# Attention stage of a hybrid decoder step: order of transposes, products with v and copies within a step

## The chip, the cores and the metric

One core of a Trainium2 chip runs the whole program in one launch. The metric is the device time of that launch in microseconds (us), as the median over runs. Lower is better. TensorE is called PE, VectorE DVE, ScalarE ACT, and SyncE, which issues the DMAs, SP.

## What is computed

One inference step of two layers over 544 tokens: 512 of a prompt and 8 sequences with 4 new tokens each. A layer has two feed-forward blocks, a token mixing with three groups of heads (dilated softmax attention, a gated recurrence, an mLSTM), and an input embedding. All is float32. The change touches the attention group only (6 heads of 64, three window and dilation settings, merged by their softmax denominators):

```python
def _dilated_prompt(q, k, v, window, dil):
    ...
    s = jnp.einsum('bnqrhd,bnkrhd->bnrhqk', qb, kb).astype(jnp.float32) * (Dh ** -0.5)
    ...
    s = jnp.where(valid, s, NEG)
    m = jnp.max(s, axis=-1)
    p = jnp.where(valid, jnp.exp(s - m[..., None]), 0.0)
    den = jnp.sum(p, axis=-1)
    num = jnp.einsum('bnrhqk,bnkrhd->bnqrhd', p, vb.astype(jnp.float32))
...
def _combine(parts):
    M = functools.reduce(jnp.maximum, [m for _, m, _ in parts])
    num = sum(nm * jnp.exp(m - M)[..., None] for nm, m, _ in parts)
    den = sum(d * jnp.exp(m - M) for _, m, d in parts)
    return num / den[..., None]
```

The kernel computes the three settings as one softmax: the mask holds, for each query and key, the logarithm of the number of settings in which the key is seen.

## The kernel before

The program is written by hand for each engine; an engine works through its own list of instructions in order, and semaphores (counters named `..._ready`, `..._done`, `used`, `lo`) order the engines against each other. When an instruction at the head of an engine's list waits, everything behind it on that engine waits too. Nothing reorders the lists: what stands first in the code runs first.

The large products (feed-forward, input and output projection) run as three passes of a split float32 product (high by high, low by high, high by low), with weights that SP loads in chunks into `raw`, ACT rounds into `wh` (`split`, L1071), and DVE completes by `wl` (`weight_lo`, L1462).

The attention stage is the loop `for i in range(STEPS_A)` with 15 steps (0 to 14). It stands once on each engine: on PE in `mix_tensor` (L935), on ACT in `mix_scalar` (L1275), on DVE in its mixing function (L1877). The prompt's work is cut into 12 pairs: pair j has three pairs of heads times four blocks of 128 queries, j // 4 is the pair of heads and j % 4 the block of queries, which sees j % 4 + 1 blocks of 128 keys. Pairs 3, 7 and 11 are therefore the longest and 0, 4 and 8 the shortest. A pair has two units u = 2j and 2j + 1, one for each head. For a pair these things happen, one after the other:

- PE `scores(j)` (L833): q times k into PSUM banks 0 and 1.
- DVE `row_max` (L1864) adds the mask and finds the maximum of each row, `exp_bias` (L1867) makes the exponent's bias.
- ACT exponent (L1280) in place in `pp`, with the row sums.
- DVE reciprocal (L1883) and normalising (`by_sum`, L1870). It signals `p_done` (the order calls it probs_ready).
- PE `turn(j)` (L845): the transposes of `pp` into banks 4 and 5. Its second condition is that ACT has copied what was there.
- ACT copies them to `ptp` (L1307; two buffers, pair by pair), and signals `pt_ready` (probs_token_major).
- PE `values(j)` (L857): the products with v into bank 6. It waits for both copies of the pair, and for DVE to have copied the result of pair j-1 out of bank 6 (`o_ready`, attention_out_ready). values(0) also waits for the third group rstd (`gr_ready`, ACT L1159).
- DVE copies the result from bank 6 into `z` (L1926) and signals `o_ready`. In DVE's list this stands in step j + 2, behind the row maxima of that step.

In step 1 ACT also computes two group rstds (`group_rstd`, L1158 and L1159), and in step 2 it rounds two tiles (`early_hi`, L1163). DVE completes them in step 2 (`early_lo`, L1628) and then makes one `weight_lo` (L1462), both ahead of its copy from bank 6.

Between these lie pieces of two other jobs. From step 3 on, `fill` (L822) is half a tile of the output projection of the other groups: 15 products of 272 columns into bank 7, evacuated by ACT (L1296). And at fixed steps the attention of the 8 sample sequences over their cache: `sample_scores` (L885, L891, steps 2, 3, 5, 7), transposes (L902, steps 5, 11), `sample_values` (L919, L925, steps 8, 10, 12, 13) and `sample_out` (L932), with DVE's and ACT's parts. The cache blocks are loaded by SP (L504) into `kv`, each as soon as the PE step that used its place is over. At the end of step 3 and 7 DVE reduces the sample scores (L1864 on `psm`).

Of the kernel before, what the change touches and what calls it, by code (L numbers as in the profile page):

```python
# [29 lines left out]
P = 128  # L30
# [69 lines left out]
PAIRS = 12  # L100
# [62 lines left out]
def build(nc, I, O):  # L163
    x_in, weights, par, rgw, consts, pe_in = I["x"], I["weights"], I["par"], I["rgw"], I["consts"], I["pe"]
    ctx = ExitStack()
    with ctx:
# [97 lines left out]
        ptp = [place(f"ptp_{i}", [P, 2, 4, P], at=a)[0] for i, a in enumerate((a_e, a_sq))]  # L264
# [137 lines left out]
        pt_done = signal("probs_transposed", 24)  # L402
# [120 lines left out]
        def _(pe):  # L523
# [125 lines left out]
            def mix_tensor(pe, L):  # L649
# [199 lines left out]
                def values(j):  # L849
                    c, qb = j // 4, j % 4  # L850
                    pe.wait_ge(pt_ready.sem, pt_ready.at(L, 2 * j + 2))
                    if j:
                        pe.wait_ge(o_ready.sem, o_ready.at(L, j))
                    for kb in range(qb + 1):
                        for p, r in enumerate(half_rows):
                            h = 2 * c + p
                            ins = pe.matmul(psum[r, 6, 0:P], vt[:, kb, h * HD:(h + 1) * HD],  # L857
                                            ptp[j % 2][:, p, kb, :], start=(kb == 0), stop=(kb == qb))
                    ins.then_inc(o_done.sem, 1)
# [75 lines left out]
                for i in range(STEPS_A):  # L935
                    if i < PAIRS:
                        scores(i)
                    if i == 0:
                        for n in range(6):
                            turn_v(n)  # L940
                    if i == 1:
                        pe.wait_ge(tm_ready.sem, tm_ready.at(L, 11))
                        for c, t in enumerate((T(1), T(3))):
                            group_mean(t, blk, [z2[:, ZQC + c]], 4 + c)
                    if i == 2:
                        pe.wait_ge(gr_ready.sem, gr_ready.at(L, 3))
                    if 2 <= i < PAIRS + 2:
                        values(i - 2)
                    if i >= FILL_STEP:
                        fill(i - FILL_STEP, 7)  # L950
                    if 1 <= i < PAIRS + 1:
                        turn(i - 1)
                    for g in range(2):
                        if i == S_OUT[g]:
                            sample_out(g)
                    for g in range(2):
                        if i == S_TURN[g]:
                            sample_turn(g)
                    for g in range(2):
                        if i == S_KA[g]:  # L960
                            sample_scores(g, 0)
                        if i == S_KB[g]:
                            sample_scores(g, 1)
                        if i == S_VA[g]:
                            sample_values(g, 0)
                        if i == S_VB[g]:
                            sample_values(g, 1)
# [94 lines left out]
        def _(act):  # L1062
# [130 lines left out]
            def mix_scalar(L):  # L1193
# [79 lines left out]


                for i in range(STEPS_A):  # L1275
                    if i < PAIRS:
                        n = (i % 4 + 1) * P
                        for u in (2 * i, 2 * i + 1):
                            act.wait_ge(mx_ready.sem, mx_ready.at(L, u + 1))
                            act.activation(pp[:, u % 4, 0:n], pp[:, u % 4, 0:n], ACT.Exp, scale=SCALE,  # L1280
                                           bias=stat[:, u % 4, 1:2],
                                           accum_out=stat[:, u % 4, 2:3]).then_inc(e_ready.sem, 1)
                    if i == 1:
                        for c in range(2):
                            group_rstd(L, 2 + c, z2[:, ZOC + c], T(1 + 2 * c), HD)
                    if i == 2:
                        for c in range(2):
                            early_hi(L, 3 + c)
                    if i >= FILL_STEP:
                        u = i - FILL_STEP  # L1290
                        d, h = u // 2, u % 2
                        if h:
                            act.wait_ge(used.sem, used.at(L, X_OB + d + 1))
                        else:
                            act.wait_ge(fill_done.sem, fill_done.at(L, d + 1))
                        act.copy(Y_OUT[d][:, h, :], psum[:, 7, 0:HALF]).then_inc(fill_ready.sem, 1)  # L1296
                        if h and d < 5:
                            split(G + d + RING)
                    if 1 <= i < PAIRS + 1:
                        j = i - 1  # L1300
                        n = j % 4 + 1
                        if j >= 2:
                            act.wait_ge(o_done.sem, o_done.at(L, j - 1))
                        for p in range(2):
                            u = 2 * j + p
                            act.wait_ge(pt_done.sem, pt_done.at(L, u + 1))
                            act.copy(ptp[j % 2][:, p, 0:n, :],  # L1307
                                     psum[:, 4 + p, 0:n * P].rearrange("p (k n) -> p k n", n=P)) \
                               .then_inc(pt_ready.sem, 1)
                    if i == 0:  # L1310
                        act.wait_ge(mk_ready.sem, mk_ready.at(L, 1))
                        act.activation(sample_counts[:], sample_counts[:], ACT.Ln).then_inc(ml_ready.sem, 1)
                    for g in range(2):
                        if i == S_MAX[g]:
                            act.wait_ge(smx_ready.sem, smx_ready.at(L, g + 1))
                            act.activation(ps_[:, :], ps_[:, :], ACT.Exp, scale=SCALE, bias=stat[:, 4, 1:2],
                                           accum_out=stat[:, 4, 2:3]).then_inc(se_ready.sem, 1)
                        if i == S_TURN[g]:
                            for q in range(2):
                                act.wait_ge(spt_done.sem, spt_done.at(L, 2 * g + q + 1))  # L1320
                                if g:
                                    act.wait_ge(kv_used.sem, kv_used.at(L, 6))
                                src = psum[:, 2 + q, :].rearrange("p (k n) -> p k n", n=P)
                                if q == 0:
                                    act.copy(pts[:, 0:4, :], src).then_inc(spt_ready.sem, 1)
                                else:
                                    act.copy(pts[:, 4:7, :], src[:, 0:3, :])
                                    act.copy(pts[0:KEYS_NEW, 7, :], src[0:KEYS_NEW, 3, :]).then_inc(spt_ready.sem, 1)
# [949 lines left out]
```

## Time and profile before

| | us |
|---|---|
| median of 3 runs | 2484.63 |
| the runs | 2484.63, 6365.06, 2481.05 |
| the profiled execution, its own time | 2484.82 |
| its span, first to last instruction | 2483.1 |
| PE busy with matmuls in the span | 2380.8 |
| DVE busy | 1184.6 |
| ACT busy | 827.2 |

The attention stage runs twice: in layer 0 from about 636 to 734 us of the span, in layer 1 about 1229 us later. A time from the span is not a time from the runs: the span leaves out some 1.7 us around the first and the last instruction. Busy PE time is modelled at the ends of matmuls, so idle time in front of an instruction, with what it waited for, says more than the busy share.

### The profile page before, as it was taken

To read this page: it belongs to the slowest core of one execution; us is meant where nothing else is said; L and a number is where in the kernel's file an instruction comes from. 1 tells how busy PE (TensorE), PEld (TensorE's weight loads), DVE (VectorE), ACT (ScalarE), POOL (GpSimd) and SP (SyncE) were. 2 spreads that over 40 slices of the span, in tenths; PEclk is the share of its full clock that TensorE was granted. 3 is DMA by queue.
4 is the path that set the end of the run, shared out by engine and by line. 5 is a ranking of instruction groups with operands and counts; after the bars stand their busy time and mean duration, and the time that the engine had idled before them with its cause. 6 is when DMAs were issued, how large, how long until landed. Compare 5 with 4: busy or idle time off the path is not lost.

```text
span 2483.1 us, 43107 instructions
## 1 busy us (share of the span) xinstructions
PE 2380.8 (96%) x18938; PEld 2288.9 (92%) x18938; DVE 1184.6 (48%) x1949; ACT 827.2 (33%) x1333; POOL 9.3 (0%) x18
## 2 busy tenths in 40 slices
PE   7999999999898999999999999999998989999996
PEld 6999999998678999999889999999985789999996
DVE  4333424764547333324663333356655573333356
ACT  4222223341335222223552222244315442222243
POOL 0000000000000000000000000000000000000000
PEclk9999999999899999999999999999999999999998
DMA  3222223221652322322222222223217422223321
GB/s 142 87 88 89 90 102 89 83 91 36 235 203 68 96 90 85 102 95 87 84 76 85 93 84 94 94 78 94 74 56 287 155 77 85 84 90 100 99 86 53
DMA packets 74467, 247.44 MB, mean 100 GB/s; under 512 B 14424, under 2 KB 16736, under 8 KB 74336
## 3 DMA queue, kind: packets, MB, share of 16 engines
q1 hardware_dynamic: 74336, 245.59, 29.4%
q8 instruction: 95, 1.56, 0.3%
q14 instruction: 36, 0.29, 0.0%
HBM read 238.68 MB, written 6.88 MB: 99 GB/s over the span
## 4 chain that ended last, share of the span: by engine, by line
PE 89%; DVE 6%; ACT 3%; DMA 1%; issue 1%; SPq 0%; DVEq 0%; ACTq 0%
PE psum L529 71%; PE psum L546 8%; PE psum L822 2%; DVE wl L1462 1%; DMA raw<-in_weights 1%; DVE x L1489 1%; PE psum L885 1%; PE psum L919 1%; ACT wh L1071 1%; PE psum L857 1%; PE psum L690 0%; PE psum L833 0%; DVE xl L1481 0%; PE psum L677 0%; PE psum L645 0%
## 5 line engine op out<-in xcount | busy, mean ns | idle before, releaser
L529 PE MATMUL psum<-xh,wh 128*128 128x272 f32 x3472 | 728.8, 291 | 12.4 <-DVE wl L1462 8.1
L1071 ACT CAST wh<-raw 128x1024 fp32r<-128x1024 f32 (+2 forms) x364 | 374.0, 1028 | 1092.6 <-PE psum L529 958.1
L529 PE MATMUL psum<-xh,wl 128*128 128x272 f32 x3472 | 723.6, 290 | 0.0
L529 PE MATMUL psum<-xl,wh 128*128 128x272 f32 x3472 | 721.6, 290 | 0.0
L1462 DVE TENSOR_TENSOR wl<-raw,wh 128x1024 fp32r<-128x1024 f32 (+2 forms) x364 | 436.2, 1199 | 288.4 <-ACT wh L1071 287.8
L529 PEld LDWEIGHTS psum<-xh,wh 128*128 128x128 f32 x3472 | 551.2, 190 | 17.1 <-DVE wl L1462 8.1
L529 PEld LDWEIGHTS psum<-xl,wh 128*128 128x128 f32 x3472 | 551.0, 190 | 0.0
L529 PEld LDWEIGHTS psum<-xh,wl 128*128 128x128 f32 x3472 | 547.7, 191 | 0.0
L529 PE MATMUL psum<-hh,wl 128*128 128x272 f32 x1232 | 255.0, 288 | 0.0
L529 PE MATMUL psum<-hh,wh 128*128 128x272 f32 x1232 | 254.7, 288 | 0.0
L529 PE MATMUL psum<-hl,wh 128*128 128x272 f32 x1232 | 254.0, 288 | 0.0
L1520 DVE TENSOR_TENSOR act_out<-act_out,psum 128x544 f32<-128x544 f32 x88 | 63.5, 721 | 285.4 <-PE psum L529 284.9
L529 PEld LDWEIGHTS psum<-hh,wh 128*128 128x128 f32 x1232 | 193.8, 188 | 0.0
L529 PEld LDWEIGHTS psum<-hl,wh 128*128 128x128 f32 x1232 | 193.6, 189 | 0.0
L529 PEld LDWEIGHTS psum<-hh,wl 128*128 128x128 f32 x1232 | 192.3, 189 | 0.0
L546 PE MATMUL psum<-xh,wh 128*128 128x272 f32 x464 | 144.3, 311 | 31.0 <-DVE xl L1481 12.9
L1516 DVE TENSOR_TENSOR act_out<-psum,r 128x544 f32<-128x544 f32 x88 | 63.7, 724 | 214.0 <-PE psum L529 184.7
L546 PE MATMUL psum<-xh,wl 128*128 128x272 f32 x464 | 138.9, 299 | 0.0
L546 PE MATMUL psum<-xl,wh 128*128 128x272 f32 x464 | 138.8, 299 | 0.0
L546 PEld LDWEIGHTS psum<-xh,wh 128*128 128x128 f32 x464 | 92.5, 199 | 38.2 <-DVE xl L1481 16.3
L1522 DVE TENSOR_TENSOR hl<-act_out,hh 128x544 fp32r<-128x544 f32 x88 | 63.8, 725 | 82.5 <-ACT hh L1116 82.5
L546 PEld LDWEIGHTS psum<-xl,wh 128*128 128x128 f32 x464 | 92.9, 200 | 0.2
(261 smaller groups left out, 2181.9 us busy)
## 6 DMA issues: line engine op xcount, KB each, us to landing
raw<-in_weights SPq DMA_DIRECT2D x340, 512.0 KB, 3.5
kv<-in_kc SPq DMA_DIRECT2D x32, 672.0 KB, 8.0
kv<-in_vc SPq DMA_DIRECT2D x32, 672.0 KB, 6.7
raw<-in_weights SPq DMA_DIRECT2D x16, 320.0 KB, 4.4
raw<-in_weights SPq DMA_DIRECT2D x8, 384.0 KB, 5.0
x<-in_x SPq DMA_DIRECT2D x4, 544.0 KB, 7.3
out_x<-x SPq DMA_DIRECT2D x8, 272.0 KB, 2.1
out_v<-z SPq DMA_DIRECT2D x2, 816.0 KB, 4.3
```

Of the source, the lines that this page charges most:

```text
L529: ins = pe.matmul(T(t)[:, h, :], w, r[:, h, :], start=first and n == 0, stop=last and n == 2)
L546: ins = pe.matmul(T(t)[:, h, :], w, r[:, h, :], start=first and n == 0, stop=last and n == 2)
L822: ins = pe.matmul(psum[:, bank, 0:HALF], w, r, start=n == 0 and o == 0, stop=n == B_BLOCKS - 1 and o == 2)
L857: ins = pe.matmul(psum[r, 6, 0:P], vt[:, kb, h * HD:(h + 1) * HD], ptp[j % 2][:, p, kb, :], start=(kb == 0), stop=(kb == qb))
L885: ins = pe.matmul(psum[32 * j:32 * j + 32, bank, o:o + k1 - k0], qbd[:, 4 * g + j, c, :], kv[:, half, j, at:at + k1 - k0], start=(c == 0), ...
L919: ins = pe.matmul(psum[rr, 2, lo_ - kb * 384:hi_ - kb * 384], pts[:, kb, rr], kv[:, half, j, lo_ - half * KV_HALF:hi_ - half * KV_HALF], s ...
L1071: act.copy(wh[:, G % RING, 0:n], raw[:, G % 2, 0:n]).then_inc(hi.sem, 1)
L1462: ve.tensor_tensor(wl[:, G % RING, 0:n], raw[:, G % 2, 0:n], wh[:, G % RING, 0:n].bitcast(F32), ALU.subtract).then_inc(lo.sem, 1)
L1489: ve.tensor_tensor(x[:, k, h], x[:, k, h], y[k][:, h], ALU.add).then_inc(xn_ready.sem, 1)
L1516: ve.tensor_tensor(act_out[:, b], T(2 * b), r2[:], ALU.mult).then_inc(gate_ready.sem, 1)
L1520: ve.tensor_tensor(act_out[:, b], act_out[:, b], T(2 * b + 1), ALU.mult).then_inc(h_ready.sem, 1)
L1522: ve.tensor_tensor(hl[:, f], act_out[:, b], hh[:, f].bitcast(F32), ALU.subtract) \
```

## The change

On PE, `turn(i - 1)` moves from behind the fill to directly behind `scores(i)`, and the products with v, which in step i were those of pair i-2 and stood ahead of the fill, are now those of pair i-1 and stand behind it. The wait of values(0) for the third group rstd moves from step 2 to step 1. On ACT the copies of the transposes of pair i-1 move from behind the exponents, the evacuation of the fill and the weight rounding to the head of the step. DVE's and SP's lists stay as they are, and so do the numbers of all semaphores.

```diff
--- before.py
+++ after.py
@@ -942,14 +942,14 @@
                         pe.wait_ge(tm_ready.sem, tm_ready.at(L, 11))
                         for c, t in enumerate((T(1), T(3))):
                             group_mean(t, blk, [z2[:, ZQC + c]], 4 + c)
-                    if i == 2:
-                        pe.wait_ge(gr_ready.sem, gr_ready.at(L, 3))
-                    if 2 <= i < PAIRS + 2:
-                        values(i - 2)
+                    if 1 <= i < PAIRS + 1:
+                        turn(i - 1)
                     if i >= FILL_STEP:
                         fill(i - FILL_STEP, 7)
                     if 1 <= i < PAIRS + 1:
-                        turn(i - 1)
+                        if i == 1:
+                            pe.wait_ge(gr_ready.sem, gr_ready.at(L, 3))
+                        values(i - 1)
                     for g in range(2):
                         if i == S_OUT[g]:
                             sample_out(g)
@@ -1273,6 +1273,17 @@
 
 
                 for i in range(STEPS_A):
+                    if 1 <= i < PAIRS + 1:
+                        j = i - 1
+                        n = j % 4 + 1
+                        if j >= 2:
+                            act.wait_ge(o_done.sem, o_done.at(L, j - 1))
+                        for p in range(2):
+                            u = 2 * j + p
+                            act.wait_ge(pt_done.sem, pt_done.at(L, u + 1))
+                            act.copy(ptp[j % 2][:, p, 0:n, :],
+                                     psum[:, 4 + p, 0:n * P].rearrange("p (k n) -> p k n", n=P)) \
+                               .then_inc(pt_ready.sem, 1)
                     if i < PAIRS:
                         n = (i % 4 + 1) * P
                         for u in (2 * i, 2 * i + 1):
@@ -1296,17 +1307,6 @@
                         act.copy(Y_OUT[d][:, h, :], psum[:, 7, 0:HALF]).then_inc(fill_ready.sem, 1)
                         if h and d < 5:
                             split(G + d + RING)
-                    if 1 <= i < PAIRS + 1:
-                        j = i - 1
-                        n = j % 4 + 1
-                        if j >= 2:
-                            act.wait_ge(o_done.sem, o_done.at(L, j - 1))
-                        for p in range(2):
-                            u = 2 * j + p
-                            act.wait_ge(pt_done.sem, pt_done.at(L, u + 1))
-                            act.copy(ptp[j % 2][:, p, 0:n, :],
-                                     psum[:, 4 + p, 0:n * P].rearrange("p (k n) -> p k n", n=P)) \
-                               .then_inc(pt_ready.sem, 1)
                     if i == 0:
                         act.wait_ge(mk_ready.sem, mk_ready.at(L, 1))
                         act.activation(sample_counts[:], sample_counts[:], ACT.Ln).then_inc(ml_ready.sem, 1)
```

PE in steps 1 and 2 of layer 0, before (without a sign or with a minus) and now (without a sign or with a plus); L845 are transposes, L857 products with v, L833 scores of pair 2, L885 the first sample scores:

```order
 L845 MATMUL psum<-con,pp 128x128 [waits probs_ready]
+L857 MATMUL psum<-ptp_119,vt 64x128 [waits probs_token_major,group_rstd_ready]
+L857 MATMUL psum<-ptp_119,vt 64x128
 L833 MATMUL psum<-z 128x384 [waits row_max_ready]
 L833 MATMUL psum<-z 128x384
-L857 MATMUL psum<-ptp_119,vt 64x128 [waits probs_token_major,group_rstd_ready]
-L857 MATMUL psum<-ptp_119,vt 64x128
 L845 MATMUL psum<-con,pp 128x128 [waits probs_token_major,probs_ready]
 L845 MATMUL psum<-con,pp 128x128
 L845 MATMUL psum<-con,pp 128x128 [waits probs_token_major,probs_ready]
 L845 MATMUL psum<-con,pp 128x128
+L857 MATMUL psum<-ptp_120,vt 64x128 [waits attention_out_ready,probs_token_major]
```

values(0) moved ahead of scores(2), and values(1) (with attention_out_ready) from step 3 to the end of step 2, directly in front of the sample scores.

DVE in step 2 of layer 0, the same before and now (L1870 normalises pair 1, L1864 and L1867 are the row maxima and biases of pair 2, L1628 is early_lo, L1462 the lower part of a weight chunk, L1926 the copy of the result of pair 0):

```order
425 L1870 TENSOR_SCALAR pp<-pp,stat 128x256 [waits row_sum_inverse_ready] x2
426 L1864 ISA pp,stat<-psum,con 128x384 [waits scores_done,probs_transposed]
427 L1864 ISA stat 128x1
428 L1864 ISA pp,stat<-psum,con 128x384
429 L1864 ISA stat 128x1
430 L1867 TENSOR_SCALAR stat<-stat 128x1 [waits row_max_found] x2
431 L1628 TENSOR_TENSOR z_split<-z,z_split 128x544 [waits stage_input_hi_ready] x2
432 L1462 TENSOR_TENSOR wl<-raw,wh 128x640 [waits chunk_hi_ready]
433 L1926 COPY z<-psum 128x128 [waits attention_out_done]
```

Nothing moved here, but what PE waits for with attention_out_ready in step 2 is now the last of these rows.

PE at the head of step 4 of layer 0, first before, then now (L833 scores of pair 4, L822 the fill, L845 transposes of pair 3):

```order
1758 L833 MATMUL psum<-z 128x128 [waits row_max_ready]
1759 L833 MATMUL psum<-z 128x128
1760 L857 MATMUL psum<-ptp_119,vt 64x128 [waits attention_out_ready,probs_token_major]
1761 L857 MATMUL psum<-ptp_119,vt 64x128 x5
1762 L822 MATMUL psum<-z_split,wh 128x272 [waits early_half_ready]
```

and now:

```order
1760 L833 MATMUL psum<-z 128x128 [waits row_max_ready]
1761 L833 MATMUL psum<-z 128x128
1762 L845 MATMUL psum<-con,pp 128x128 [waits probs_token_major,probs_ready]
1763 L845 MATMUL psum<-con,pp 128x128 x3
1764 L845 MATMUL psum<-con,pp 128x128 [waits probs_token_major,probs_ready]
1765 L845 MATMUL psum<-con,pp 128x128 x3
1766 L822 MATMUL psum<-z_split,wh 128x272 [waits early_half_ready]
```

The transposes, which wait for the normalised probabilities of pair 3, stand directly behind the scores; the products with v and the fill that were between them are gone from there.

## Rows read from the trace of the kernel before

**Rows 1.** The page: busy time of PE, and the chain that ended last by engine.
```profile
PE 2380.8 (96%) x18938; PEld 2288.9 (92%) x18938; DVE 1184.6 (48%) x1949; ACT 827.2 (33%) x1333; POOL 9.3 (0%) x18
...
PE 89%; DVE 6%; ACT 3%; DMA 1%; issue 1%; SPq 0%; DVEq 0%; ACTq 0%
```

**Rows 2.** Waits of PE, 636 to 734 us: total, times, longest.
```profile
PE psum L857 <- ACT ptp L1307: 4.0, 3, 2.8
...
PE psum L845 <- DVE pp L1870: 1.2, 1, 1.2
```

**Rows 3.** Timeline of PE, layer 0, steps 2 to 7: start, duration, instruction, [idle before].
```profile
646.23 0.92 PE L833 MATMUL psum<-z 64*128 64x384 f32 x4 [0.48 <-DVE stat L1867]
649.95 0.44 PE L857 MATMUL psum<-ptp,vt 128*64 128x128 f32 x4 [2.80 <-ACT ptp L1307]
651.60 1.11 PE L845 MATMUL psum<-con,pp 128*128 128x128 f32 x4 [1.20 <-DVE pp L1870]
652.64 4.71 PE L885 MATMUL psum<-kv,qbd 128*32 128x456 f32 x24
...
664.52 0.49 PE L833 MATMUL psum<-z 64*128 64x128 f32 x4
...
670.41 1.09 PE L857 MATMUL psum<-ptp,vt 128*64 128x128 f32 x16 [0.99 <-ACT ptp L1307]
...
675.52 2.46 PE L885 MATMUL psum<-kv,qbd 128*32 128x456 f32 x24 [0.85 <-ACT pts L1328]
...
682.96 0.66 PE L857 MATMUL psum<-ptp,vt 128*64 128x128 f32 x8 [0.19 <-ACT ptp L1307]
```

**Rows 4.** Timeline of PE, layer 1, step 2.
```profile
1878.64 0.44 PE L857 MATMUL psum<-ptp,vt 128*64 128x128 f32 x4 [2.80 <-ACT ptp L1307]
...
1881.33 3.36 PE L885 MATMUL psum<-kv,qbd 128*32 128x456 f32 x24
```

**Rows 5.** Timeline of ACT, layer 0, steps 1 to 4.
```profile
646.00 0.51 ACT L1280 ACTIVATE pp<-pp,stat 128x256 f32<-128x256 f32 x1 [0.51 <-DVE stat L1867]
...
648.83 0.66 ACT L1159 ACTIVATE z<-z 128x544 f32<-128x544 f32 x1
649.39 0.41 ACT L1307 COPY ptp<-psum 128x128 f32<-128x128 f32 x2
652.86 0.62 ACT L1280 ACTIVATE pp<-pp,stat 128x384 f32<-128x384 f32 x1 [3.05 <-DVE stat L1867]
...
654.07 1.18 ACT L1163 CAST z_split<-z 128x544 fp32r<-128x544 f32 x2
...
669.29 1.07 ACT L1307 COPY ptp<-psum 128x512 f32<-128x512 f32 x2
```

**Rows 6.** Timeline of DVE, layer 0, steps 2 to 4.
```profile
651.19 0.62 DVE L1870 TENSOR_SCALAR pp<-pp,stat 128x256 f32<-128x256 f32 x2
...
656.75 0.28 DVE L1926 COPY z<-psum 128x128 f32<-128x128 f32 x1
...
664.80 1.11 DVE L1864 CUSTOM_DVE_ANT_0 psm<-psum,sample_mask 128x912 f32<-128x912 f32 x1 [4.26 <-PE psum L891]
...
666.21 0.89 DVE L1870 TENSOR_SCALAR pp<-pp,stat 128x512 f32<-128x512 f32 x2
```

**Rows 7.** Timelines of PE and DVE in steps 6 and 7; last, a fill in the chain.
```profile
677.91 0.92 PE L833 MATMUL psum<-z 64*128 64x384 f32 x4
...
680.16 0.28 DVE L1926 COPY z<-psum 128x128 f32<-128x128 f32 x1
...
681.58 0.73 DVE L1870 TENSOR_SCALAR pp<-pp,stat 128x384 f32<-128x384 f32 x2
...
683.62 2.07 PE psum L822 x15
```

**Rows 8.** Windows: length, PE, PEld, DVE, ACT, POOL busy (instructions), PE clock, DMA share, GB/s.
```profile
646.00:650.00 4.00, 0.96 (x6) 0.41 (x7) 1.50 (x3) 3.75 (x10) 0.00 (x0) 1.00 1.02 423
...
652.00:656.00 4.00, 4.00 (x24) 1.30 (x26) 2.21 (x8) 2.92 (x8) 0.00 (x0) 0.50 0.87 352
```

## The prediction

> **What bounds the kernel now.** I read the totals first: TensorE (PE) is busy for 96% of the span and makes 89% of the chain that ended last [rows 1]. So any work that PE gains or loses counts in full. The change adds and drops no instruction; it only puts PE's and ACT's instructions in another order. What it can alter is the time in which PE sits idle inside the attention stage, and the clock at which PE runs there.
>
> Second, the waits of PE in that stage in layer 0, 636 to 734 us [rows 2]. Three belong to the steps that are moved: 4.0 us in which the products with v (L857) wait for ACT's copies of the transposes, 1.2 us before transposes (L845), and 0.5 us before scores (L833, seen in rows 3). The others in that view stand between instructions that stay neighbours.
>
> Third, the timeline of PE through steps 1 to 5, to see where these sit [rows 3]. Step 1 ends with the transposes of pair 0; scores of pair 2 start at 646.23 after 0.48 idle, so the transposes ended at 645.75. values(0) starts at 649.95 after 2.80 idle. turn(1) starts at 651.60 after 1.20 idle. Then come the first sample scores, at 652.64. From there PE runs nearly without a gap; 0.99 us is left in front of values(3) at 670.41 and 0.19 in front of values(5) at 682.96. Layer 1 repeats this: 2.80 us idle before its values(0) too [rows 4]. I take every idle time of layer 0 for both layers.
>
> Fourth, what ACT and DVE do in the same steps [rows 5, 6], because the two new neighbours of PE wait for them.
>
> **Part 1: steps 1 and 2.** Now values(0) stands in step 1, right behind turn(0), and it still waits for the third group rstd (ACT L1159), which ended at 649.49 [rows 5]. ACT now makes the copies of pair 0 (0.41 us for two) ahead of the exponents of pair 1. The first of these copies finds its input ready at 645.6 and the exponents started at 646.00 before [rows 5], so I move all that follows on ACT by 0.1 us (at least 0, at most 0.41). rstd ends at 649.6, and with the 0.15 us lag that stood between the last copy (649.80) and values(0) (649.95), values(0) starts at 649.75. So PE is idle from 645.75: 4.0 us. values(0) takes 0.44 and scores(2) 0.92, up to 651.05. The normalised probabilities of pair 1 still hang on DVE: its L1870 ran at 651.19, behind the work on rstd [rows 6]; 0.1 later, turn(1) starts at 651.7, after 0.65 idle, and ends at 652.8.
>
> Now comes the new wait. values(1) writes the same PSUM bank as values(0), so it waits for DVE's copy of that result (L1926, attention_out_ready). In DVE's order this copy is behind row_max of pair 2, two early_lo (L1628), and one weight_lo (L1462); before, it ran at 656.75 and ended at 657.03 [rows 6]. Nobody waited for that, since values(1) came in step 3. Early_lo waits for ACT's L1163, which was at 654.07 [rows 5] and is now behind the copies of pair 1: turn(1) ends at 652.8, its second copy at about 653.15, and the exponents that started at 652.86 (rows 5) start at 653.2. That is 0.3 us later, so DVE's copy ends at 657.3 and values(1) starts at 657.4. PE waits from 652.8: 4.6 us. Behind values(1) in PE's queue stand the sample scores, with everything after them. Before: 0.48 + 2.80 + 1.20 = 4.48 us idle; now: 4.0 + 0.65 + 4.6 = 9.25. **Term: +4.8 us a layer**; with ACT moved by 0 or by 0.5 it is +4.4 or +5.2.
>
> **Part 2: steps 4 and 8.** turn(3) and turn(7) now follow the scores directly. Their probabilities are made by DVE in step 4 (8), and at the end of step 3 (7) DVE first reduces the sample scores. In step 3 DVE is released by the last sample score (L891) and reduces from 664.80 on (1.11 us), and L1870 on pair 3 starts at 666.21, two in 0.89 us [rows 6], so the first half is ready at 666.65. Before, values(2) and a fill lay in between. Now only the scores of pair 4 do, which started at 664.52 and took 0.49 [rows 3]. From 665.0 to 666.7 is 1.7 us. Step 8 has the same rows some 24 us later. **Term: +1.7 twice, +3.4 a layer**; at least 3.0, at most 3.8 if the second half of the pair is late as well.
>
> **Part 3: what goes.** values(i-1) now waits for copies that ACT makes first thing in its step, behind transposes that end one fill earlier. A fill takes 2.07 us [rows 7], and two copies of four blocks 1.07 [rows 5], so from step 3 on the copies lie beside the fill. DVE's copy of the last result must be over too: for pair 6 the scores began at 677.91 and took 0.92, and that copy ran at 680.16 and took 0.28 [rows 7], 1.6 us behind the scores, against turn plus fill of at least 2.3 us (pairs of four blocks, with longer row maxima, some 0.3 us more). **Term: -0.99 - 0.19 = -1.2 us a layer.**
>
> **Part 4: turn(i-1) straight behind scores(i), in the other steps.** The chain is scores, row max, exponent, normalising, turn. For pair 6 the scores start at 677.91 and DVE's L1870 for it begins at 681.58, so its first half is there at 681.95 [rows 7]: 4.0 us. In that time PE now does scores(6) 0.87, turn(5) 0.5, fill 2.07, values(5) 0.6 and scores(7) 1.06, in all 5.1 us. Slack 1.1 us. In step 11 a copy of the sample result on DVE makes about 0.1 us more. **Term: 0 to +0.1 a layer.** That 1.1 us is all the cover that is left of the 3.8 or so it had with values and fill in between.
>
> **Part 5: the clock.** In layer 0 the granted clock went from 1.00 in 646 to 650 us, where PE was busy 0.96 of 4 us, to 0.50 in 652 to 656 [rows 8], of its two levels the lower, 1.2 GHz. The first sample scores therefore took 4.71 us, against 2.46 for as many matmuls of the same shape in step 5 [rows 3]. In layer 1 they took 3.36 [rows 4], between the two, so the clock came back inside them. The pause is now longer and the sample scores start 5.3 us later. They can take between 2.46 and 4.71 in each layer. I take 4.0 in both, which is their mean (4.04): 0 in sum. Ends: -3.1 us for both layers, if both run at 2.4 GHz; +1.35 us if both run wholly at 1.2 GHz.
>
> The Trainium skill ("TensorE: Matmul & The Clock Gate", Why this matters for your kernels) speaks against this change: pauses between bursts of matmuls take the clock down to half. By that, the new 4.6 us pause costs twice, once itself and once as slow matmuls behind it. The trace agrees that idling lowers it (1.00 to 0.50 after the stretch at 0.96 of 4 us busy), but there the clock is already down when the new pause begins, so by the row the pause adds little, and by the rule it is the rival named third below.
>
> **DMA.** The next k/v block is fetched when the first sample scores are over. It had from 657.35 to 675.52; both ends move by 5 to 6 us, so nothing new. SP's queue, which holds the weight loads behind those fetches, moves with it.
>
> **Sum.** 4.8 + 3.4 - 1.2 + 0.0 = 7.0 us a layer, 14.0 for two. The profiled execution took 2484.8 us (span 2483.1), and the median of the runs is 2484.6, so the same sum holds against it: 2484.8 + 14.0 = 2498.8, say **2499 us**, 0.6% slower. A measurement of this kernel can tell about 2% from no change, or 50 us, so this is "the same".
>
> **Rivals.**
> First, the new waits are hidden and only the old ones go: 2484.8 - 2 x 1.2 = 2482 us. For it: DVE sat idle for 4.26 us before the sample scores came [rows 6], so it has room. Against it: the DVE copy at 656.75 is fixed by DVE's own order, which the change leaves alone. Chance 0.08.
>
> Second, the turns wait in every step, since Part 4's slack of 1.1 us is made of rows of another order (ACT's evacuations may fall between exponents and copies). With 1 us in eight steps of each layer: 2499 + 16 = 2515 us. Chance 0.08.
>
> Third, the clock stays low past the sample scores, over step 3: sample scores +1.35 as above, and scores, turn and fill of step 3 (1.1 + 0.7 + 2.1 = 3.9 us) at half rate in both layers, 7.8 more: 2508 us. Chance 0.06.
>
> Fourth, on the slower side: the shorter steps with pauses (4.0, 4.6, 1.7, 1.7) keep the clock at 1.2 GHz to the end of the stage. About 65 us of matmuls in a layer would take twice as long: 2499 + 130 = 2629 us. It passes 2% once some 18 us a layer run at half rate. Against it: the sample scores of step 5 ran at full rate (2.46 us), some 5 us behind the wait of 0.99 us in front of values(3) [rows 3]. Chance 0.02.
>
> My forecast has the rest, 0.76. Its own range is 2494 (9.3 us: low ends of parts 1 and 2 and of the clock) to 2502 (17.2 us, their high ends). Two of the three runs before lie 3.6 us apart (2481.05 and 2484.63), and with that and the third rival the range is 2490 to 2509. Faster by over 2%: 0.01; slower by over 2%: 0.02; within: 0.97.
>
> **What would show it.** Right: in step 2 PE's L857 waits for DVE's L1926 for some 4.6 us in each layer; L845 waits for L1870 for about 1.7 us twice a layer; no L857 waits for ACT's copies after step 2; no new wait on a DMA. Each step fails alone: if values(1) starts before 656, I misread DVE's order; if L845 waits in steps 6, 7, 9 or 10, Part 4 is wrong; if L885's first 24 matmuls take well under 4 us in both layers, the clock term is. A span under 2490 would mean that something I hold for fixed moved.

## Result and profile after

The changed kernel takes 2497.1 us (median of 6 runs, 2495.62 to 2501.78) against 2484.58 us. The ratio is 1.0057, with a 95% interval of 1.0043 to 1.0071: 0.6% slower, some 14 us (11 to 18). The medians lie 12.5 us apart; the ratio is estimated from all runs of both kernels but one of the kernel before that took 6365.06 us, and it is what is used below. Against a bar of 2% this is no difference; by its interval it is a small loss. The profiled execution has a span of 2494.3 us against 2483.1, which is 11.2 us more.

The totals of the page after show the same amount of instructions, as many as before, and TensorE's (PE's) busy time even 4.5 us lower [rows 1]. So the loss is idle time:

```profile
span 2494.3 us, 43107 instructions
...
PE 2376.3 (95%) x18938; PEld 2284.1 (92%) x18938; DVE 1184.6 (47%) x1949; ACT 829.2 (33%) x1333; POOL 9.3 (0%) x18
```

Which idle time, the waits of PE in the attention stage of layer 0 say (the view of [rows 2], over 636 to 746 us; total, times, longest):

```profile
PE psum L857 <- DVE z L1926: 4.6, 1, 4.6
PE psum L845 <- DVE pp L1870: 4.3, 3, 1.8
PE psum L857 <- ACT z L1159: 3.8, 1, 3.8
```

Before, L857 waited 4.0 us for ACT's copies (L1307) and L845 1.2 us for L1870 [rows 2]. The wait for the copies is gone wholly, from every step, and three others stand in its place; the 3.8 us are what values(0) now waits for the rstd, where it waited 2.8 of those 4.0 us for its copies. In layer 1 the view gives the same three numbers. 4.6 + 4.3 + 3.8 = 12.7 us against 4.0 + 1.2 + 0.5 = 5.7 before: 7.0 us more in a layer.

The timeline of PE puts them in their steps (compare [rows 3]):

```profile
645.55 0.38 PE L845 MATMUL psum<-con,pp 128*128 128x128 f32 x2
649.73 0.44 PE L857 MATMUL psum<-ptp,vt 128*64 128x128 f32 x4 [3.80 <-ACT z L1159]
650.10 0.92 PE L833 MATMUL psum<-z 64*128 64x384 f32 x4
651.79 1.12 PE L845 MATMUL psum<-con,pp 128*128 128x128 f32 x4 [0.77 <-DVE pp L1870]
657.52 1.12 PE L857 MATMUL psum<-ptp,vt 128*64 128x128 f32 x8 [4.62 <-DVE z L1926]
658.58 3.88 PE L885 MATMUL psum<-kv,qbd 128*32 128x456 f32 x24
662.38 1.13 PE L833 MATMUL psum<-z 64*128 64x512 f32 x4
...
671.77 1.09 PE L845 MATMUL psum<-con,pp 128*128 128x128 f32 x8 [1.73 <-DVE pp L1870]
```

From the transposes of pair 0 at 645.55, values(0) waits 3.80 us for the rstd, turn(1) 0.77 for DVE, and values(1) 4.62 for DVE's copy. The first sample scores (L885) start at 658.58 and not at 652.64. The last row is turn(3) in step 4; turn(7) waits 1.76 us in the same way. In DVE's timeline the copy that PE waits for is the last of a chain behind ACT's L1163, 0.35 us later than in [rows 6]:

```profile
655.08 1.36 DVE L1628 TENSOR_TENSOR z_split<-z,z_split 128x544 fp32r<-128x544 f32 x2 [1.95 <-ACT z_split L1163]
656.36 0.82 DVE L1462 TENSOR_TENSOR wl<-raw,wh 128x640 fp32r<-128x640 f32 x1
657.10 0.28 DVE L1926 COPY z<-psum 128x128 f32<-128x128 f32 x1
```

For all runs I read one measure more from the timeline of PE: the time from the start of turn(0) (the first L845) to the start of the last group mean (L677 on `xh_sq`). I call it the length of the stage. Before it is 731.55 - 645.38 = 86.17 us in layer 0 and 84.73 in layer 1; after, 737.92 - 645.55 = 92.37 and 92.36. That is 6.2 and 7.6 us more, 13.8 in both. In layer 0 the rows from which it is taken are these two for the kernel before, and for the changed kernel the first of the PE rows above and the third here:

```profile
645.38 0.38 PE L845 MATMUL psum<-con,pp 128*128 128x128 f32 x2
731.55 2.92 PE L677 MATMUL psum<-xh_sq,con 128*128 128x272 f32 x12
737.92 2.92 PE L677 MATMUL psum<-xh_sq,con 128*128 128x272 f32 x12
```

### The profile page after: what moved, and what is told of

The parts are those of the page before. It is cut to its first block, busy times and chain, and to the rows that moved or that the text cites. A ratio compares the mean times of both kernels' runs of the same rounds, so it can differ in the third digit from the quotient of the medians.

```text
span 2494.3 us, 43107 instructions
## 1 busy us (share of the span) xinstructions
PE 2376.3 (95%) x18938; PEld 2284.1 (92%) x18938; DVE 1184.6 (47%) x1949; ACT 829.2 (33%) x1333; POOL 9.3 (0%) x18
## 4 chain that ended last, share of the span: by engine, by line
PE 89%; DVE 7%; ACT 3%; DMA 1%; issue 1%; SPq 0%; DVEq 0%; ACTq 0%
PE psum L529 71%; PE psum L546 7%; PE psum L822 2%; DVE wl L1462 1%; DVE x L1489 1%; DMA raw<-in_weights 1%; PE psum L885 1%; PE psum L919 1%; PE psum L845 1%; PE psum L857 1%; PE psum L677 1%; DVE xl L1481 1%; ACT wh L1071 1%; PE psum L833 0%; PE psum L690 0%
## 5 line engine op out<-in xcount | busy, mean ns | idle before, releaser
L1462 DVE TENSOR_TENSOR wl<-raw,wh 128x1024 fp32r<-128x1024 f32 (+2 forms) x364 | 436.0, 1198 | 287.5 <-ACT wh L1071 286.9
```

What stands on the lines that cost most here:

```text
L1462: ve.tensor_tensor(wl[:, G % RING, 0:n], raw[:, G % 2, 0:n], wh[:, G % RING, 0:n].bitcast(F32), ALU.subtract).then_inc(lo.sem, 1)
```

## Experiments

Eight kernels ran, each beside the kernel before on the same chip; medians of before are 2484.2 in the first four and 2481.78 in the last four, so the ratios are compared, not the medians. The table gives what the ratio says in microseconds (ratio less 1, times the median of before), beside how much longer the two stages of its one profiled execution are together than the 170.9 us of before (last column).

| kernel | ratio, 95% interval | by the ratio, us | stage, layer 0 and 1, us | against before, us |
|---|---|---|---|---|
| changed kernel | 1.0057 [1.0043, 1.0071] | +14.2 | 92.37, 92.36 | +13.8 |
| pe_only | 1.0223 [1.0201, 1.0246] | +55.4 | 110.40, 111.12 | +50.6 |
| act_only | 1.0002 [0.9993, 1.0011] | +0.5 | 85.97, 85.98 | +1.1 |
| copy_first | 1.0046 [1.0032, 1.0059] | +11.4 | 91.72, 88.14 | +9.0 |
| norm_first | 1.0035 [1.0022, 1.0047] | +8.7 | 89.67, 89.70 | +8.5 |
| both | 1.0018 [1.0007, 1.0028] | +4.5 | 86.33, 86.25 | +1.7 |
| behind_samples | 1.0038 [1.0025, 1.0052] | +9.4 | 89.68, 89.65 | +8.4 |
| late_norm | 0.9975 [0.9961, 0.9990] | -6.2 | 81.93, 82.43 | -6.5 |
| late_norm2 | 0.9974 [0.9963, 0.9986] | -6.5 | 83.44, 81.58 | -5.9 |

The two columns agree within 3 us everywhere but for the run with PE's half alone, where they are 5 apart. So nearly all that these edits do, they do in this stage.

### PE's half alone (pe_only)

Against the kernel before; ACT's list stays as it was:

```diff
-                    if i == 2:
-                        pe.wait_ge(gr_ready.sem, gr_ready.at(L, 3))
-                    if 2 <= i < PAIRS + 2:
-                        values(i - 2)
+                    if 1 <= i < PAIRS + 1:
+                        turn(i - 1)
                     if i >= FILL_STEP:
                         fill(i - FILL_STEP, 7)
                     if 1 <= i < PAIRS + 1:
-                        turn(i - 1)
+                        if i == 1:
+                            pe.wait_ge(gr_ready.sem, gr_ready.at(L, 3))
+                        values(i - 1)
```

> Only PE's half of the change: transposes of pair i-1 directly behind the scores, products with v of i-1 behind the fill; ACT's copies stay behind its exponents, the evacuation of the fill and the weight rounding. My theory (the order of ACT's copies is what hides them beside the fill): from step 3 on values(i-1) waits for the evacuation of the fill (0.4 us), in five steps a weight rounding (0.72), and both copies (0.44 to 1.07), some 16 us a layer; 2497 + 32 = 2529 us. Rival (PE's order alone sets the time, ACT has room): 2497 us as the changed kernel.

Measured: 2538.64 us, ratio 1.0223, the only run over 2%. The waits of PE in layer 0 (636 to 760 us):

```profile
PE psum L857 <- ACT ptp L1307: 19.9, 11, 4.2
PE psum L857 <- DVE z L1926: 4.5, 1, 4.5
PE psum L845 <- DVE pp L1870: 3.9, 3, 1.8
```

L857 waits for ACT's copies in 11 places, 19.9 us; the longest, 4.2, is that of values(0), which also has the rstd ahead of it, so 15.7 remain for the steps behind, where 16 were expected. What makes them is seen in ACT's timeline of step 4: the evacuation of the fill, a weight rounding, and only then the copies:

```profile
676.33 0.39 ACT L1296 COPY xl_y<-psum 128x272 f32<-128x272 f32 x1 [1.27 <-PE psum L822]
676.61 0.73 ACT L1071 CAST wh<-raw 128x640 fp32r<-128x640 f32 x1
677.24 1.07 ACT L1307 COPY ptp<-psum 128x512 f32<-128x512 f32 x2
```

The row of PE's timeline that waits for them is values(3):

```profile
678.36 1.75 PE L857 MATMUL psum<-ptp,vt 128*64 128x128 f32 x16 [2.07 <-ACT ptp L1307]
```

The order of ACT's copies is what PE's new order lives on. Against the changed kernel the two stages together are 36.8 us longer. The waits make 30.9 of this (28.3 and 28.0 us in the two layers against 12.7 in each). The other 5.9 us were not expected; products at half rate are in them (1.75 us for 16 here against 1.09). By the ratios the loss against the changed kernel is 41.2 us, so another 4 us or so lie outside the stages, and no row here explains them.

### ACT's half alone (act_only)

Against the kernel before; PE keeps values(i - 2), fill(i - 3), turn(i - 1) in this order:

```diff
                 for i in range(STEPS_A):
+                    if 1 <= i < PAIRS + 1:
+                        j = i - 1
...
+                            act.copy(ptp[j % 2][:, p, 0:n, :],
...
                         if h and d < 5:
                             split(G + d + RING)
-                    if 1 <= i < PAIRS + 1:
-                        j = i - 1
...
-                            act.copy(ptp[j % 2][:, p, 0:n, :],
```

> Only ACT's half: copies first, PE in the order of before. My theory: the waits of 0.99 and 0.19 us in front of values(3) and values(5) go, values(0) starts 0.2 us earlier, but the evacuation of the fill now comes after copies and exponents and makes PE wait some 0.3 to 0.5 us in front of three fills: between 0 and -2 us, 2483 to 2485. Rival (the loss of the change is ACT's exponents coming later): 2490 or more.

Measured: 2484.1 us, ratio 1.0002: nothing. The small terms are as expected in kind, with one that I had missed. In the timeline of PE in layer 0 values(0) waits 2.40 and not 2.80, but the transposes behind it wait 1.62 and not 1.20 since DVE is what they wait for, and the sample scores of step 5 wait longer, for ACT's `pts`:

```profile
649.69 0.44 PE L857 MATMUL psum<-ptp,vt 128*64 128x128 f32 x4 [2.40 <-ACT z L1159]
651.75 1.11 PE L845 MATMUL psum<-con,pp 128*128 128x128 f32 x4 [1.62 <-DVE pp L1870]
...
674.67 2.46 PE L885 MATMUL psum<-kv,qbd 128*32 128x456 f32 x24 [1.93 <-ACT pts L1328]
```

So copies ahead of exponents cost nothing by themselves; the loss of the change is not theirs.

### DVE's copy first (copy_first)

Against the changed kernel, on DVE:

```diff
-                    if i == 2:
-                        for c in range(2):
-                            early_lo(L, 3 + c)
-                        weight_lo(L * X_ALL + X_OB + 3)
                     if 2 <= i < PAIRS + 2:
...
                           .then_inc(o_ready.sem, 1)
+                    if i == 2:
+                        for c in range(2):
+                            early_lo(L, 3 + c)
+                        weight_lo(L * X_ALL + X_OB + 3)
```

> The changed kernel, and in step 2 DVE copies the result of pair 0 out of bank 6 ahead of early_lo and weight_lo. My theory (the 4.6 us wait of values(1) is DVE's order): values(1) starts at about 653.4 instead of 657.5 us, its wait falls from 4.6 to about 0.5, 4.1 us a layer: 2497.1 - 8.2 = 2489 us; the clock over the sample scores can move this by 3 us. Rival (the wait only shows time in which PE would stand still anyway, for k/v loads or ACT): within 1 us of 2497.

Measured: 2493.84 us, ratio 1.0046. The wait fell as expected, from 4.62 to 0.58 us in both layers, which settles that it was DVE's order. But the time fell only by some 3 us, not 8. In layer 1 the stage is 4.2 us shorter than in the changed kernel; in layer 0 only 0.65. The timeline of layer 0 shows why:

```profile
654.51 1.12 PE L857 MATMUL psum<-ptp,vt 128*64 128x128 f32 x8 [0.58 <-DVE z L1922]
655.57 4.20 PE L885 MATMUL psum<-kv,qbd 128*32 128x456 f32 x24
...
669.09 1.75 PE L845 MATMUL psum<-con,pp 128*128 128x128 f32 x8 [1.73 <-DVE pp L1870]
```

The pause of 1.73 us before turn(3) is as long as in the changed kernel, but behind it the transposes take 1.75 us and not 1.09. The windows of that stretch give the granted clock (third number from the end):

```profile
668.00:670.00 2.00, 0.92 (x6) 0.92 (x7) 1.97 (x14) 1.15 (x2) 0.00 (x0) 0.84 0.80 223
670.00:672.00 2.00, 2.00 (x11) 2.00 (x11) 1.12 (x5) 1.72 (x5) 0.00 (x0) 0.50 1.01 387
672.00:674.00 2.00, 2.00 (x18) 1.85 (x19) 0.59 (x4) 0.56 (x4) 0.00 (x0) 0.81 1.05 426
```

It was at 0.50 of full speed, the lower of its two levels, over the transposes, and came back in the fill behind them. From turn(3) to values(3), transposes and fill take 4.47 us (669.09 to 673.56), 2.90 in the changed kernel (671.77 to 674.67): 1.6 us given back. The same happened once more in step 8, behind the pause of 1.76 us before turn(7); the clock was at 0.67 in 696 to 698 and at 0.50 in 698 to 700 us:

```profile
695.49 1.09 PE L845 MATMUL psum<-con,pp 128*128 128x128 f32 x8 [1.76 <-DVE pp L1870]
699.73 1.25 PE L857 MATMUL psum<-ptp,vt 128*64 128x128 f32 x16
```

Here values(7) starts 4.24 us behind turn(7), where 2.90 would do, and takes 0.16 us longer. That cost 1.5 us, and the first sample scores took 4.20 and not 3.88 us. 1.6 + 1.5 + 0.3 = 3.4 us is what layer 0 lacks: its wait fell by 4.04 us and its stage by 0.65.

### Normalising first (norm_first)

Against the changed kernel, on DVE:

```diff
-                    if 1 <= i < PAIRS + 1:
...
+                    if 1 <= i < PAIRS + 1 and i - 1 not in EARLY_NORM:
+                        normalise(i - 1)
...
+                    if i in S_MAX:
+                        normalise(i)
                     for g in range(2):
                         if i == S_MAX[g]:
                             ve.wait_ge(kv_used.sem, kv_used.at(L, 2 * g + 2))
```

EARLY_NORM is (3, 7), and `normalise` holds the reciprocal and by_sum of a pair as they were.

> The changed kernel, and in steps 3 and 7 DVE normalises the pair of that step ahead of reducing the sample scores. My theory: the waits of 1.73 and 1.76 us in front of turn(3) and turn(7) go in both layers: 2497.1 - 7.0 = 2490 us. Rival (those transposes wait for ACT's exponents or PSUM, not for DVE's order): 2497 us and L845 still waits.

Measured: 2493.0 us, ratio 1.0035: some 5.5 us better than the changed kernel by the ratios, where 7 were expected. The waits of turn(3) and turn(7) are gone: L845 waits only the 0.77 us of step 2. A new wait takes a part back, 0.39 us twice a layer:

```profile
PE psum L857 <- ACT ptp L1284: 0.8, 2, 0.4
PE psum L845 <- DVE pp L1870: 0.8, 1, 0.8
```

With turn(3) earlier, ACT's copies now stand behind its exponent of the sample scores, which waits for DVE's reduction:

```profile
671.87 1.06 ACT L1316 ACTIVATE psm<-psm,stat 128x912 f32<-128x912 f32 x1 [4.25 <-DVE stat L1867]
...
672.93 1.05 ACT L1284 COPY ptp<-psum 128x512 f32<-128x512 f32 x2
```

3.49 - 0.78 = 2.7 us a layer, and the stage is 2.70 and 2.66 us shorter than in the changed kernel.

### Both of them (both)

The edits of copy_first and norm_first together, of which these are the two heads:

```diff
+                    if 1 <= i < PAIRS + 1 and i - 1 not in EARLY_NORM:
+                        normalise(i - 1)
...
                           .then_inc(o_ready.sem, 1)
+                    if i == 2:
+                        for c in range(2):
+                            early_lo(L, 3 + c)
```

> The changed kernel with both DVE repairs: the copy of the first result ahead of early_lo and weight_lo, and pairs 3 and 7 normalised ahead of the reduction. Alone they gave -3.3 and -4.1 us (2493.8 and 2493.0), where the waits of PE fell by 8.1 and 5.4. In the run with the first repair alone the clock dropped once more in layer 0, behind the 1.73 us pause in step 4. My theory (waits add up, and that second drop goes with its pause): from turn(0) to the last group mean 85.5 us in both layers and 2497.1 - 13.5 = 2484 us, no drop of the clock in step 4. Rival (each repair is worth what it gave alone): 2497.1 - 7.4 = 2490 us.

Measured: 2486.79 us against 2481.78, ratio 1.0018. Against the changed kernel's 1.0057 this is 0.39%, 9.7 us; the sum of the two alone is 2.8 + 5.5 = 8.3 us by the ratios, 13.5 were expected. The intervals are too wide for the total to decide between the two. The stages are 86.33 and 86.25 us, 12.2 less than the changed kernel in both layers together (4.9 and 5.4 came from the two alone, 10.2 in sum), where 85.5 each were expected. In both layers the clock stayed at 1.00 over steps 4 and 8, so no second drop came. But the first drop came earlier, inside the pause before values(0): the clock is at 0.66 in 646 to 648 us and at 0.50 behind it, and layer 1 does the same. In layer 0:

```profile
648.07 0.70 PE L857 MATMUL psum<-ptp,vt 128*64 128x128 f32 x4 [3.80 <-ACT z L1159]
648.69 1.65 PE L833 MATMUL psum<-z 64*128 64x384 f32 x4
...
653.16 4.28 PE L885 MATMUL psum<-kv,qbd 128*32 128x456 f32 x24
```

These products took 0.44 and 0.92 us in the changed kernel; nearly all of the difference hides in what was the wait of 0.77 us before turn(1). The sample scores do not hide: 4.28 and 4.22 us, against 3.68 in layer 1 of copy_first, from which the 85.5 came. So the waits add up, and where the clock falls moves the sum by 0.8 us a layer.

### Products behind the sample scores (behind_samples)

Against the changed kernel, on PE:

```diff
-                        values(i - 1)
+                        if i != 2:
+                            values(i - 1)
...
+                    if i == 2:
+                        values(1)
```

> The changed kernel, repaired on PE instead of DVE: only values(1) moves, behind the first sample scores. My theory: the sample scores start at about 652.9 instead of 658.6 us, DVE's copy (ends at 657.4) is over when they are, and the wait of 4.6 us goes: 4.6 us a layer, 2497.1 - 9.2 = 2488 us, up to 3 us more if the clock drops in step 4 again. Rival (the wait moves along with values(1)): 2495 or more, and L857 still waits over 3 us for DVE.

Measured: 2491.91 us, ratio 1.0038. The sample scores start at 652.59, as expected, and the wait of 4.62 is gone from in front of them. But they are over at 655.9, before DVE's copy, so 1.38 us stay (1.36 in layer 1):

```profile
652.59 3.31 PE L885 MATMUL psum<-kv,qbd 128*32 128x456 f32 x24
657.28 0.66 PE L857 MATMUL psum<-ptp,vt 128*64 128x128 f32 x8 [1.38 <-DVE z L1929]
...
667.25 1.29 PE L845 MATMUL psum<-con,pp 128*128 128x128 f32 x8 [1.73 <-DVE pp L1873]
```

Neither theory had that. The sample scores were a long enough cover only at half rate (4.71 us in [rows 3]), and here they took 3.31 and 3.33 us. And in both layers the clock dropped again at step 4, where transposes and fill took 4.45 us and not 2.90. The windows of layer 1:

```profile
1900.00:1902.00 2.00, 2.00 (x12) 2.00 (x11) 1.50 (x8) 1.82 (x6) 0.00 (x0) 0.55 1.02 425
1902.00:1904.00 2.00, 2.00 (x12) 1.85 (x12) 0.55 (x3) 0.10 (x2) 0.00 (x0) 0.59 1.02 419
```

### A version that beats both (late_norm, late_norm2)

late_norm is made from the changed kernel and has the edit of norm_first. Besides, values(0) on PE waits for the second rstd only (first piece), and ACT makes them in the other order (second piece). On DVE the copy of the first result stands at the head of step 2, behind the normalising of pair 1, and the work on the rstd tiles moves from step 1 behind the row maxima of step 2 (third piece):

```diff
-                            pe.wait_ge(gr_ready.sem, gr_ready.at(L, 3))
+                            pe.wait_ge(gr_ready.sem, gr_ready.at(L, 2))
...
-                        for c in range(2):
+                        for c in (1, 0):
                             group_rstd(L, 2 + c, z2[:, ZOC + c], T(1 + 2 * c), HD)
...
+                        ve.wait_ge(gr_ready.sem, gr_ready.at(L, 3))
+                        for c in range(2):
+                            early_normed(L, 3 + c, z2[:, ZOC + c])
                         for c in range(2):
                             early_lo(L, 3 + c)
                         weight_lo(L * X_ALL + X_OB + 3)
```

> An attempt at a better version than both. The changed kernel; pairs 3 and 7 normalised early; DVE's work on the two rstd tiles (early_normed) moved behind the row maxima of step 2; the copy of the first result at the head of DVE's step 2 part; ACT makes the rstd of the tile in banks 6 and 7 first and values(0) waits for that alone. My theory: values(0) starts 1.2 us earlier, L845 waits for DVE nowhere, L857 only in step 1 (2.6 us) and once or twice for 0.4 us; from turn(0) to the last group mean 83 us a layer: 2497.1 - 18.7 = 2478 us. Rival (ACT's copies of pair 1, behind the rstds, and early_hi now end last in step 2): 2484.

Measured: 2476.52 us against 2481.78 of before, ratio 0.9975 (0.9961 to 0.9990): faster than the kernel before by 6.2 us, and than the changed one by some 20. The expectation was 6.6 under before. The timeline of layer 0:

```profile
649.20 0.44 PE L857 MATMUL psum<-ptp,vt 128*64 128x128 f32 x4 [2.60 <-ACT z L1159]
649.56 0.92 PE L833 MATMUL psum<-z 64*128 64x384 f32 x4
650.41 0.66 PE L845 MATMUL psum<-con,pp 128*128 128x128 f32 x4
651.58 0.66 PE L857 MATMUL psum<-ptp,vt 128*64 128x128 f32 x8 [0.52 <-ACT ptp L1284]
652.17 2.46 PE L885 MATMUL psum<-kv,qbd 128*32 128x456 f32 x24
...
656.37 0.88 PE L845 MATMUL psum<-con,pp 128*128 128x128 f32 x6 [0.67 <-DVE pp L1870]
```

Three waits are left where 3.8, 0.8 and 4.6 us were (two more, of 0.39 and 0.41 us, stand before values(3) and values(7)), the sample scores take 2.46 us, so at full rate, and the stage is 81.93 us. "L845 waits for DVE nowhere" was wrong: in layer 0 turn(2) waits 0.67, behind what I had moved on DVE.

Not all of the gain over the kernel before is idle time. The stages are 6.5 us shorter together. The waits of the moved steps make 2.9 of this (4.6 and 3.9 us in the two layers, against 5.7 in each before). The sample scores make 2.4: 2.46 and 3.23 us against 4.71 and 3.36. That is the clock, and no run tells how much of it the order brings about and how much is where the clock happened to fall in these executions.

late_norm2 moves ACT's exponent of the sample scores behind the exponents of the next step.

```diff
+                    for g in range(2):
+                        if i == S_MAX[g] + 1:
+                            act.wait_ge(smx_ready.sem, smx_ready.at(L, g + 1))
```

> As the run before, and ACT's exponent of the sample scores moves from the end of step 3 (7) behind the exponents of step 4 (8), since the copies of pair 3 (7) waited behind it and values(3), values(7) for them (0.39 us each, twice a layer). My theory: those 0.8 us a layer go, 1.6 us less than the run before. Rival (the sample transposes in step 5 then wait for it): no gain.

Measured: 2476.48 us, the same. The wait of L857 for the copies fell from 1.3 us in three places to 0.5 in one in layer 0, as expected, but a new wait took half of it back: turn(4) in step 5 waits 0.43 us for DVE's L1871 in both layers. The runs cannot show the rest, and the stages (83.44 and 81.58) do not either: in layer 0 the clock was down from values(0) on, which took 0.70 and not 0.44 us.

## Why the prediction was right

Forecast 2499 us and 14.0 us of loss; measured 2497.1, and by the ratio 14.2 (10.7 to 17.6). The mechanism was right in its parts. That the total came within 0.2 us is luck: the interval is wider, and terms that I had not seen cancel. Step by step:

- **Part 1, steps 1 and 2, +4.8 us a layer.** The three waits were put at 4.0, 0.65 and 4.6 us and are 3.80, 0.77 and 4.62: 9.19, less 4.48, is 4.7. values(0) was to start at 649.75 and starts at 649.73, although the whole stage is 0.17 us later here: the rstd ended at 649.68, and the lag behind it was 0.05 us and not the 0.15 that I took from the copies. DVE's copy was to end at 657.3 and ends at 657.38. That the cause is DVE's order, copy_first shows: with this order alone changed the wait is 0.58.
- **Part 2, steps 4 and 8, +3.4.** 1.73 and 1.76 us, together 3.49. norm_first shows that it is the order of normalising and reducing on DVE.
- **Part 3, -1.2.** No L857 waits for ACT's copies in either layer. pe_only shows that this hangs on ACT's half of the change.
- **Part 4, 0 to +0.1.** No wait of L845 in steps 6, 7, 9 or 10. For pair 6 the first half of the probabilities was ready at 687.3 us and turn(6) started at 688.25: 0.9 us of slack, where 1.1 was forecast. In step 11 turn(10) starts 0.15 us behind the end of the scores.
- **Part 5, the clock, 0.** The first sample scores were put at 4.0 us in both layers and took 3.88 and 3.83. A small thing was missed: values(1), moved to the end of the pause, now runs at half rate itself and takes 1.12 us where [rows 3] and the sum have 0.66 for such products, 0.46 us a layer. Against it stand the sample scores, 0.4 us shorter in the two layers together than before, and the scores of step 3 in layer 0, 1.13 us where they took 1.38 before, with the clock still down.
- **Sum.** 7.0 us a layer. The waits grew by just that, 14.0 us in both layers; with +0.9, -0.4 and -0.25 us from the clock it would be 14.3, and the stages grew by 6.2 and 7.6, 13.8. The half microsecond that is left was not traced. That layer 1 lost more is the clock of before, which had favoured it (3.36 against 4.71 us for the sample scores).

What the stages leave: in the profiled execution the stage of layer 0 ends 6.4 us late (737.92 against 731.55), that of layer 1 begins only 3.8 us late (1877.86 against 1874.06). In between no instruction moved, but the lead of the kernel before did: read from DVE's instructions it is 6.4 us at 750, 4.8 at 818, 6.2 at 1289 and 4.3 at 1796 us. Where it shrinks, the granted clock was lower in the kernel before. Over 750 to 800 us it was 0.94 before and 0.97 in the same stretch of the changed kernel, 6 us later; over 1630 to 1680 us it was 0.97 and 1.00. In 1250 to 1300 us it was the other way about (0.98 before, 0.91 after), and there the lead grew. These 2.6 us make the span 11.2 and not 14 us longer. The ratio over all runs has them back, so I take them for the clock of these two executions; no experiment was made on it, and it stays open.

Of the rivals, the first (waits hidden) falls with the 4.62 us; the second (turns wait everywhere) with the view of waits; the third (clock down over step 3) and the fourth (clock down to the end) too, since the scores of step 3 took 1.13 us, at full rate, and in layer 0 the windows from 662 us on stand at 1.00 to the end of the stage. The Trainium skill's rule on pauses ("TensorE: Matmul & The Clock Gate", Why this matters for your kernels) named the risk and the trace agrees in kind: values(1), at 1.12 us, and most of the sample scores ran at half rate behind the long pause. It added only 0.46 us a layer, which fits that the clock was at 0.50 already when the long pause began, at 652.9 us, as in the kernel before ([rows 8]).

## What to carry to other kernels

When a consumer on one engine is moved a step earlier, read the full list of the engine that frees its buffer, from the last instruction known to be on time to the one that signals: the slack that nobody used is what is given away. Moves on several engines belong together, and one half can be worse than the whole: PE's half alone cost 55 us, both 14, and ACT's alone nothing. What was lost could be won back mostly on the engine that the change left alone, whose order had to follow.

## What was not expected of the hardware

A pause of 1.73 or 1.76 us before the same eight transposes left the granted clock at 1.00 in both layers of the changed kernel. In layer 0 of copy_first it was followed by a drop to 0.50 twice, in steps 4 and 8, and in behind_samples in step 4 of both layers. In step 4 the transposes then took 1.26 to 1.75 us and not 1.09; in step 8 only the fill and the products behind them were slowed. The instructions around are the same; what differs is when they come. Each drop cost 1.5 to 1.6 us, nearly as much as the pause itself, and two of them took back most of what copy_first won in layer 0.

The first sample scores ran wholly at full rate, in 2.46 us, in two stages only: layer 0 of late_norm and layer 1 of late_norm2, where no wait in steps 1 to 3 is over 2.6 us. Everywhere else they took 3.2 to 4.7 us. Short waits are not enough for it: act_only has none over 2.4 us there and needed 3.32 and 3.64 us, and layer 1 of late_norm, with the same waits of values(0) and values(1) to within 0.06 us, needed 3.23. What decides it was not tested.
